# Another order for the first products of the second matmul, the gated sums and the output stores, and the third gated group squared by ScalarE

**Profile.** How to read it: one execution, slowest core, us unless ns; L and a number is a source line. 1 busy time by engine, 2 the same in 40 slices (tenths; PEclk the granted TensorE clock), 3 DMA queues, 4 the chain that set the end, 5 groups by cost and what they waited for, 6 DMA issues and landing times.

```text
span 2730.9 us, 42230 instructions; the slowest of 8 cores (2705.9 to 2730.9 us)
## 1 busy us (share of the span) xinstructions
PE 2542.2 (93%) x12568; PEld 1191.4 (44%) x12568; DVE 1668.2 (61%) x2709; ACT 1227.0 (45%) x2096; POOL 1199.4 (44%) x1309
## 2 busy tenths in 40 slices
PE   5999999999989999988897999999999999999996
PEld 2544444444534434533353444454345443444442
DVE  4654546644667666777765655676556655567555
ACT  2433255444334446544443434654544444464434
POOL 5035343444104564366630456435661056634656
PEclk9889999999999999999998999999999999999998
DMA  8888869684773434366567243324445444322341
GB/s 182 213 161 184 205 119 182 129 144 93 233 222 105 135 116 147 68 197 172 178 189 240 85 139 132 116 76 153 157 153 182 168 141 147 129 82 87 122 150 75
DMA packets 139084, 403.37 MB, mean 148 GB/s; under 512 B 26224, under 2 KB 73328, under 8 KB 126960
## 3 DMA queue, kind: packets, MB, share of 16 engines
q1 hardware_dynamic: 90384, 285.07, 31.8%
q0 software_dynamic: 38112, 55.58, 14.4%
q10 hardware_dynamic: 10368, 60.04, 6.7%
HBM read 351.37 MB, written 104.86 MB: 167 GB/s over the span
## 4 chain that ended last, share of the span: by engine, by line
PE 71%; DVE 11%; DMA 9%; issue 4%; POOL 2%; ACT 1%; SPq 0%; DVEq 0%; POOLq 0%; ACTq 0%
PE bank L666 20%; PE bank L606 15%; PE bank L470 10%; PE bank L799 8%; PE bank L534 4%; PE bank L853 4%; PE bank L896 4%; DMA y<-h 4%; PE bank L572 2%; DVE Z L1487 2%; DMA scr_s<-Z 2%; POOL Z L1798 2%; DVE Z L1504 2%; PE bank L450 2%; DVE Z L1502 2%
## 5 line engine op out<-in xcount | busy, mean ns | idle before, releaser
L1798 POOL TENSOR_TENSOR Z<-Z 128x512 f16<-128x512 f32 x512 | 549.3, 1087 | 458.7 <-ACT Z L1056 457.8
L666 PE MATMUL bank<-Z 128*128 128x512 f16 x2688 | 631.3, 387 | 87.3 <-POOL Z L1798 72.2
L1268 DVE TENSOR_TENSOR h<-bank,h 128x512 f32<-128x512 f32 x640 | 433.4, 688 | 397.4 <-PE bank L666 170.0
L666 PEld LDWEIGHTS bank<-Z 128*128 128x128 f16 x2688 | 263.8, 99 | 432.6 <-issue 143.0
L606 PE MATMUL bank<-xnT,Z 128*128 128x512 f16 x1792 | 436.4, 381 | 4.1 <-DVE Z L1445 4.1
L1487 DVE TENSOR_TENSOR Z<-bank,Z 128x512 f32<-128x512 f32 x336 | 228.9, 689 | 334.3 <-PE bank L606 272.4
L1848 POOL TENSOR_TENSOR h<-h,Z 128x512 f32<-128x512 f32 x288 | 364.9, 1283 | 137.3 <-DVE h L1268 113.6
L470 PE MATMUL bank<-xnT,Z 128*128 128x512 f16 x1792 | 411.2, 390 | 3.0 <-DVE xnT L1246 3.0
L606 PE MATMUL bank<-Z 128*128 128x512 f16 x1344 | 359.4, 396 | 21.4 <-DVE Z L1487 20.8
L1056 ACT ACTIVATE Z<-Z 128x512 f32<-128x512 f32 x336 | 210.4, 629 | 370.4 <-DVE Z L1487 370.4
L1117 ACT ACTIVATE Z<-bank 128x512 f32<-128x512 f32 x288 | 162.8, 597 | 275.5 <-PE bank L666 271.6
(11 more groups left out here) (116 smaller groups left out, 2562.8 us busy)
## 6 DMA issues: line engine op xcount, KB each, us to landing
Z<-w_c SPq DMA_DIRECT2D x130, 512.0 KB, 4.8
Z<-w_c SPq DMA_DIRECT2D x64, 896.0 KB, 4.6
Z<-mix_c SPq DMA_DIRECT2D x30, 1024.0 KB, 8.8
w_c<-Z SPq DMA_DIRECT2D x28, 896.0 KB, 6.4
Z<-w POOLq DMA_DIRECT2D x48, 512.0 KB, 7.9
h<-x SPq DMA_DIRECT2D x32, 512.0 KB, 16.6
Z<-w POOLq DMA_DIRECT2D x16, 1024.0 KB, 15.4
w_c<-Z ACTq DMA_DIRECT2D x16, 1024.0 KB, 9.1
```

Of the source, the lines that this page charges most:

```text
L666: ins = pe.e.matmul(banks[b][:], lhsT=lhs, rhs=w2_b(ws)[:, kc, :], start=start and kc == ks[0], stop=stop and kc == ks[-1], skip_group_che ...
L1268: dve.e.tensor_tensor(out=h[:, tb, cols], in0=banks[b][:], in1=h[:, tb, cols], op=ALU.add).then_inc(*sig("h", mt, stage, tb, d))
L1798: pool.e.tensor_tensor(out=hid[:, col, s * 512:(s + 1) * 512], in0=t_, in1=t_, op=ALU.mult).then_inc(*sig("sq", *key))
```

**Old kernel.**

- median of three runs: 2741.08 us
- the profiled execution, its own time: 2732.64 us
- its span (slowest core, number 5): 2730.9 us (other cores from 2705.9)
- TensorE busy: 2542.2 us, 93%
- VectorE, ScalarE, GpSimd busy: 1668.2, 1227.0, 1199.4 us
- mean granted TensorE clock, core 5: 0.965
- share of TensorE in the chain that ended last: 71%

**Reference program.**

```python
def reference(x, ...):                       # x: (16, 2048, 1024) float32
    h = x
    # layer 0
    h = h + conv_mixers(rms_norm(h, ...))            # projection, conv 31 + layer norm + silu, conv 3 with gates, projection
    h = h + squared_relu_mlp(rms_norm(h, ...), w1[0], w2[0])
    # layer 1
    h = h + chunked_spatial_gating(rms_norm(h, ...)) # projection, gelu, 128x128 mixing in chunks, gate, projection
    h = h + squared_relu_mlp(rms_norm(h, ...), w1[1], w2[1])
    return rms_norm(h, final_norm_g)

def squared_relu_mlp(h, w1, w2):             # w1: 1024 x 4096, w2: 4096 x 1024
    a = jax.nn.relu(h @ w1)
    return (a * a) @ w2
```

**Patch.** TensorE takes all four parts of `n1` of the first job ahead of `fourth`, then `fifth`, `n1` of the second job, and only then `n2` of the first. ScalarE squares the `m3` group (second half of the tokens, columns 4 to 7) itself, right behind its relu, ahead of the last copy; the relu of that group also comes ahead of the one on `via_r`. At the last group with a second matmul in blocks, ScalarE's relu on `via_r` comes behind its first `kept1`. VectorE forms `hs1` and `hs3`, then does `via_r`, and then `hs2` and `hs4`; at the end of the groups `hs2` stays ahead of both `hs4`. The stores of `y` go out on ScalarE's queue between the sigmoids of `mixer0`, those of the last macro tile stay on SyncE's.

```diff
--- before.py
+++ after.py
@@ -336,7 +336,8 @@
             return "xn_dve" if n == 0 and mt == 0 and tb % 2 == 1 else "xn"
 
         def sq_key(mt, L, fq, s, col):
-            return "sq", mt, L, fq, s, col
+
+            return "sq_act" if s == 1 and col >= 4 and not is_plain(fq, col % 4) else "sq", mt, L, fq, s, col
 
         def load_mix(eng, who, mt, name, *after):
 
@@ -418,6 +419,14 @@
             eng.wait_ge(*at("w2p_", L, fq, d))
             eng.e.dma_start(out=w2_c[L, fq][:, d * 4096:(d + 1) * 4096], in_=flat(w2_p(fq, d))
                             ).then_inc(*dma("wb_w2", w2_slot(fq, d), L, fq, d))
+
+        def made(mt):
+
+            return NAT if w2_plain(mt) else (0, 4, 1, 5, 2, 6, 3, 7)
+
+        def write_y(eng, mt, tb):
+            eng.wait_ge(*at("final", mt, tb))
+            eng.e.dma_start(out=x_rows(y, mt, tb), in_=h[:, tb, :]).then_inc(*dma("out", tb, mt, tb))
 
         def last_in_mlp(mt, L, d):
 
@@ -736,12 +745,11 @@
                     for tb in tbs if pre else ():
                         transpose(mt + 1, 0, tb)
 
-                j0.first((0, 1, 2))
+                j0.first()
                 last.fourth()
+                last.fifth()
+                j1.first()
                 j0.second((0, 1, 2))
-                last.fifth()
-                j0.first((3,))
-                j1.first()
                 last.third()
                 j1.second((0, 1, 2))
                 j0.seventh((0, 1, 2))
@@ -989,6 +997,10 @@
                     g_free[q] = m, s
                     act.e.activation(out=gbuf[q], in_=banks[bank_of["a_g", mt, m, s]][:],
                                      func=AF.Sigmoid).then_inc(*sig("a_sig", mt, m, s))
+                    if mt > 0 and k > 0:
+                        write_y(act, mt - 1, made(mt - 1)[k - 1])
+                if mt > 0:
+                    write_y(act, mt - 1, made(mt - 1)[NTB - 1])
                 if mt > 0:
                     for m in range(2):
                         load_w1(act, "a", mt, 0, 0, m, ("a_v", mt, 3, 1))
@@ -1085,9 +1097,15 @@
                     relu((*q, row, col), t_, t_)
 
                 def relu_third(m):
-                    t_ = r_take((*q, 1, 4 + m), ("sq", *q, 1, 4 + m))
+                    key = *q, 1, 4 + m
+                    t_ = r_take(key, ("sq_act", *key))
                     act.wait_ge(*at("m3", *q, m))
-                    relu((*q, 1, 4 + m), banks[bank_of["m3", *q, m]][:], t_)
+                    relu(key, banks[bank_of["m3", *q, m]][:], t_)
+
+                def square_third(m):
+                    key = *q, 1, 4 + m
+                    act.wait_ge(*at("relu", *key))
+                    act.e.activation(out=hid[:, 4 + m, 512:1024], in_=rbuf[r_of[key]], func=AF.Square).then_inc(*sig("sq_act", *key))
 
                 m0 = PLAIN if fq == 0 else 0
                 for m in range(m0, 4):
@@ -1099,14 +1117,16 @@
                     if m < 3:
                         snap("snap2", "m6", m, 0, m)
                     if m > m0:
+                        relu_third(m - 1)
                         relu_via("via_r", "snap2", m - 1, 0, m - 1)
-                        relu_third(m - 1)
+                        square_third(m - 1)
                     if m == 3:
                         snap("snap2", "m6", m, 0, m)
-                relu_via("via_r", "snap2", 3, 0, 3)
                 if w2_plain(mt):
+                    relu_via("via_r", "snap2", 3, 0, 3)
                     relu_via("via_c", "snap7", 3, 0, 7)
                     relu_third(3)
+                    square_third(3)
                     plain_tail(mt, L, fq)
                     return
 
@@ -1491,9 +1513,10 @@
                         if to_form:
                             weight_sum_2(*q, *to_form.popleft())
 
+                lo, hi = hid[:, :, 0:512], hid[:, :, 512:1024]
+
                 def gated_sums(kc):
 
-                    lo, hi = hid[:, :, 0:512], hid[:, :, 512:1024]
                     for s, col in ((0, kc), (0, 4 + kc), (1, kc)):
                         dve.wait_ge(*at(*sq_key(*q, s, col)))
                     dve.e.tensor_tensor(out=Hs[:, SUMS["s1"], kc, :], in0=lo[:, kc, :], in1=lo[:, 4 + kc, :],
@@ -1501,11 +1524,13 @@
                     dve.wait_ge(*at("hs1", *q, kc))
                     dve.e.tensor_tensor(out=lo[:, kc, :], in0=hi[:, kc, :], in1=lo[:, kc, :],
                                         op=ALU.subtract).then_inc(*sig("hs3", *q, kc))
+
+                def second_sum(kc):
+                    dve.wait_ge(*at("hs1", *q, kc))
                     dve.e.tensor_tensor(out=Hs[:, SUMS["s2"], kc, :], in0=Hs[:, SUMS["s1"], kc, :], in1=hi[:, kc, :],
                                         op=ALU.subtract).then_inc(*sig("hs2", *q, kc))
 
                 def last_sum(kc):
-                    lo, hi = hid[:, :, 0:512], hid[:, :, 512:1024]
                     dve.wait_ge(*at("hs2", *q, kc))
                     dve.wait_ge(*at(*sq_key(*q, 1, 4 + kc)))
                     dve.e.tensor_tensor(out=Hs[:, SUMS["s4"], kc, :], in0=hi[:, 4 + kc, :], in1=Hs[:, SUMS["s2"], kc, :],
@@ -1534,9 +1559,12 @@
                         token_sums(mt, L, c, "s4")
                     if blocks and m >= 2:
                         gated_sums(m - 2)
+                    if m > m0:
+                        via("via_r", "m4", "snap2", m - 1)
+                    if blocks and m >= 2:
+                        second_sum(m - 2)
                         last_sum(m - 2)
                     if m > m0:
-                        via("via_r", "m4", "snap2", m - 1)
                         form((3, 4)[int(fq == 0)])
                 via("via_r", "m4", "snap2", 3)
                 via("via_c", "m5", "snap7", 3)
@@ -1545,6 +1573,7 @@
                     return
                 for kc in (2, 3):
                     gated_sums(kc)
+                    second_sum(kc)
                 for kc in (2, 3):
                     last_sum(kc)
                 form(8)
@@ -1831,11 +1860,9 @@
                     if m > m0:
                         square(*q, 0, 4 + m - 1)
                         square(*q, 0, m - 1)
-                        square(*q, 1, 4 + m - 1)
                         next_w1(*q, m - 1)
                 square(*q, 0, 3)
                 square(*q, 0, 7)
-                square(*q, 1, 7)
                 next_w1(*q, 3)
 
             def plus_kept(name, mt, L, fq, j):
@@ -1979,14 +2006,6 @@
                     sp.wait_ge(*at("out", mt - 1, tb))
                 sp.e.dma_start(out=h[:, tb, :], in_=x_rows(x, mt, tb)).then_inc(*dma("x", tb, mt, tb))
 
-            def write_y(mt, tb):
-                sp.wait_ge(*at("final", mt, tb))
-                sp.e.dma_start(out=x_rows(y, mt, tb), in_=h[:, tb, :]).then_inc(*dma("out", tb, mt, tb))
-
-            def made(mt):
-
-                return NAT if w2_plain(mt) else (0, 4, 1, 5, 2, 6, 3, 7)
-
             def mixer0(mt):
                 for m in range(4):
                     ab = abuf[m % 2]
@@ -2006,11 +2025,7 @@
                     if mt == 0 and gp == 4:
                         sp.e.dma_start(out=cst[:], in_=bigc[:, 0:2048]).then_inc(*dma("cst", ""))
                     if mt > 0:
-                        write_y(mt - 1, made(mt - 1)[gp])
-                    if mt > 0 and gp >= 4:
-                        load_x(mt, made(mt - 1)[gp - 4])
-                for k in range(4, NTB) if mt > 0 else ():
-                    load_x(mt, made(mt - 1)[k])
+                        load_x(mt, made(mt - 1)[gp])
                 for m in range(5):
                     if m > 0:
                         sp.wait_ge(*at("scr_s", mt, m - 1))
@@ -2115,7 +2130,7 @@
                         load_conv_weights(mt + 1, chunk)
                 if L == 1 and mt + 1 == NMT:
                     for tb in made(mt):
-                        write_y(mt, tb)
+                        write_y(sp, mt, tb)
 
             sp.e.dma_start(out=sm[:], in_=smallp).then_inc(*dma("sm", ""))
             load_x(0, 0)
```

**After the run.** Faster: a run takes 5.0% less time than it did.

The kernel after takes 2602.26 us (median of four runs, 2594.07 to 2620.89) against 2737.88 us for the kernel before (four runs). The ratio, formed over the single executions and so not quite the quotient of the two medians, is 0.9496, with a 95% interval of 0.941 to 0.9583: faster by 135.6 us. The slowest core of the profiled execution after has a span of 2619.3 us, the others of 2564.0 to 2611.4 us.

A forecast was written before the change was run, and what follows sets the result against it. TensorE was taken to bound the kernel where the change acts. Wait 55 to 60, low clock 25 to 30 and conv mixers 15 to 18 less 3 to 6 us: together about 93, so 2741 - 93 = 2648 us, range 2612 to 2692.

The forecast's parts named there:

- The wait at the transition from the first to the second matmul: In 24 quarters with second matmul in blocks, TensorE's wait for GpSimd's square: 55 to 60 of 72.2 us go.
- The low clock at the transitions: Half clock costs about 2 us for some nine products at each transition; if most goes, another 25 to 30 us.
- The conv mixers: Stores on ScalarE's queue take 15 to 18 us off TensorE's 27.1 us bounce wait, less 3 to 6 us.
- The deduction: In the conv mixers, 3 to 6 us lost because 4 MB of stores of y run beside the scr_a bounces.
- The strongest way to the other side: Last copy behind ScalarE's square holds TensorE, low clock stays; convolution loses 5 us per tile: about 2735 us; within 2%: 0.12.

**Why the prediction was wrong.**

The forecast was 2648 us, 93 us less than the 2741 us of before, in a range from 2612 us; the time measured is 2602.3 us, 135.6 us less. The direction and the waits were right, and the step that failed is the sum: all three of its terms were too small. They were also added up low: as given they make 89 to 105 us, 97 us in the middle, and 93 us was taken.

**The wait at the transition from the first to the second matmul, put at 55 to 60 of 72.2 us.** It measured 75.3 us: over the six MLPs with a second matmul in blocks (macro tiles 2 to 4) TensorE's idle time fell from 109.2 to 33.9 us. The wait for GpSimd's square, 72.2 us on the core with the longest span, went whole. The forecast held 12 to 17 us back, because the new square on ScalarE stands ahead of the last copy and was thought to make TensorE idle half a microsecond at each of the 24 transitions. On the core with the longest span that wait came to 3.3 us in all, in 12 transitions: VectorE starts `via_r`, the sum that the relu, the square and the last copy on ScalarE wait for, 0.47 us ahead of the first product of the second matmul, where it had started 1.31 us behind it, and the whole ScalarE chain moves up by 1.8 us. TensorE's waits for such sums of VectorE fell too, from 20.8 to 16.3 us on that core. The forecast named the earlier `via_r` but did not move the chain's clock times with it.

**The low clock at the transitions, put at 25 to 30 us.** The time in which products ran at half clock fell from 69.4 to 3.5 us in these MLPs; at half clock 65.9 us do the work of 33 us, so the term is 33 us. The two together are 108 us, and the six MLPs did get 110.1 us shorter. The forecast counted about 2 us at a transition, 48 us for the 24, and took little more than half of it; in fact half clock cost 34.7 us in these MLPs (half of the 69.4 us), and nearly all of it went. That the clock is a cost of its own was shown by filling the wait of the kernel before with twelve repeated products: with 12 products more at each transition the kernel took 2700.4 us, ratio 0.9891 (0.984 to 0.9943), and the products of these MLPs ran at half clock for only 7.0 us. The Trainium skill, in "TensorE: Matmul & The Clock Gate", section "HAM oscillation — how this bites in real kernels", prices time at the lower clock at half its length. The trace agrees within 2 us: filling took 62.4 us of products at half clock away, which is 31 us by that price; it put 2 us more of products in than it took of idle time, so 29 us should go, and these MLPs took 27.6 us less.

**The conv mixers, put at 15 to 18 us less 3 to 6 us.** They got 22.4 us shorter (377.1 to 354.7 us over macro tiles 2 to 4). The part for the `scr_s` bounces, which take the output of the convolution through DRAM, was too small: on the core with the longest span all 27.1 us of that wait went, though up to 7.6 us of it are left on other cores. The deduction fits: the stores of y do press on the earlier bounces, and the wait for `scr_a`, the input of the convolution, rose from 1.5 to 7.1 us on that core, and from 1.7 us or less to as much as 10.7 us over all cores; with the stores and loads put back it is 1.8 us or less. Over these mixers the idle time fell by 17.5 us net. The forecast also left out that products ran for 14.4 us at half clock behind these waits, of which 1.7 us are left; that is another 6 us. With the stores and loads put back alone the kernel took 2619.2 us, ratio 0.9603 (0.9552 to 0.9653), and the mixers 375.3 us. The Trainium skill says in "DMA: Bandwidth & Descriptors", section "Issuing engines are not separate DMA queues", that issuing on several engines saves only sequencer time, usually small beside the transfer. What was saved here is another time, which that section does not speak of: the loads of x held SyncE's queue for 24.06 us, waiting for stores, and a `scr_s` store whose input was there left 11.3 us later; after the change the loads held the queue for 4.60 us.

**The strongest way to the other side, a chain on ScalarE as long as GpSimd's and slow bounces,** did not come in the change, but its first half was real. With VectorE's old order put back alone the last copy comes 1.8 us later, TensorE idles 1.97 us for it, and the kernel took 2657.6 us, ratio 0.9731 (0.9679 to 0.9783).

**The main cause** of the measured outcome is the transition: 110 of 132.5 us in the traces, 75 us of them idle time and 33 us low clock; the stores and loads are the other 22 us. Within the transition the one part that nothing stands in for is `via_r` ahead of two of the gated sums: putting it back cost 66 us of the MLPs' time. TensorE's new order and ScalarE's square each remove what is left of the wait, and either is nearly enough: with the order put back alone these MLPs lost 1.8 us, with the square back on GpSimd alone 17.3 us, almost all in the second macro tile, and with both put back 55.3 us (the kernel took 2651.7 us). The kernel's own time does not tell the first two from the whole change (2608.0 and 2600.7 us against 2602.3 us). The forecast counted all three as taken off the path, without asking which of them TensorE would still have had to wait for. Open is what ScalarE's new order of the relus gives, and which part of the 22 us is the stores' queue and which the loads' earlier place: no run puts one of these back alone.

**What to carry to other kernels.**

When a wait ends behind a chain over several engines, write the chain's times relative to the waiting instruction, move them by what the change moves, and only then ask what is left; a small new step ahead of the wait costs little if the chain has moved up by more (here 3.3 us in all). Price the low clock behind each wait as a term of its own in every stage, mixers too, and look in an in-order queue for a ready transfer that stands behind one which waits. Where three edits shorten one path, put each back alone: the effects are not a sum.

**What the runs showed of the hardware that was not expected.**

Where TensorE waited 2.94 us at a transition, the four transitions of an MLP had 10.2 us at 1.2 GHz; where it waited 1.97 us they had 6.8 us, and where it waited 1.33 us none; and repeated products that compute nothing new, put in place of the wait, made the kernel 1.1% faster.

A sum on VectorE (128x1024, f16) took 681 ns in the mean where GpSimd was idle and 1537 ns where a GpSimd instruction ran beside it all the way. Moving 14 squares of an MLP from ScalarE to GpSimd so made the same 227 VectorE instructions busy for 160.9 us in place of 151.0 us.

Beside 1.0 and 0.5 the clock record has a third level, 0.8125. In the kernel after, core 5 ran 50 to 200 us and later 740 to 900 us mostly at it, in the windows of its stretches:

```profile
50.00:200.00 150.00, 149.02 (x690) 72.03 (x689) 87.81 (x123) 57.38 (x93) 28.93 (x39) 0.82 0.79 182
740.00:900.00 160.00, 156.77 (x707) 72.69 (x706) 102.23 (x151) 69.28 (x115) 33.27 (x40) 0.84 0.43 144
```

while core 2 of the same execution had 0.97 in the first of them, and 735 products in place of 690:

```profile
50.00:200.00 150.00, 139.30 (x735) 70.59 (x738) 94.20 (x134) 62.97 (x104) 33.71 (x44) 0.97 0.84 199
```

The kernel before has such stretches too, on other cores (six cores with 158 to 161 us each, cores 6 and 7 with none), so the change is not their cause. A stretch costs 15 us or more: the first MLP of the third macro tile took 236.4 and 236.7 us on the two cores of before that had most of it there, and 219.3 to 221.0 us on the others; after the change the conv mixer and first MLP of the second macro tile took 353.4 and 352.3 us together on the two cores with a stretch there, and 324.1 to 331.1 us on the others. So a few microseconds between the times of two of these kernels say little, and the stages of cores without a stretch say more. The Trainium skill, in "TensorE: Matmul & The Clock Gate", section "Seeing it yourself", tells of a current limit that takes a whole die to 13/16 of the clock, which is 0.8125, and holds it while the load lasts. The level agrees with these traces; the rest does not: before the change cores 4 and 5 had such a stretch and cores 6 and 7 of their die had none, and on core 5 from 250 to 300 us the granted clock was 1.00 again with TensorE busy without a gap.
